# RWKV-7 scan: the triangular inverse in packed 32x32 blocks on quarters of the array, with kr and state read in place

**Trace summary.** The page is one execution under the profiler, slowest core; times in us unless marked ns, Lnnn a source line. Parts: engine busy times, 40 slices in busy tenths (PEclk is TensorE's granted clock), DMA queues, the critical chain, the costliest instruction groups (busy, mean ns, idle before and its releaser), DMA issues.

```text
span 861.5 us, 18064 instructions
## 1 busy us (share of the span) xinstructions
PE 797.0 (93%) x7652; PEld 696.2 (81%) x7652; DVE 661.8 (77%) x703; ACT 424.3 (49%) x622; POOL 128.1 (15%) x201
## 2 busy tenths in 40 slices
PE   2899999899989998999998989898989999999997
PEld 2699798788867787999997879885667999999975
DVE  5788988999877599999999475499864797545552
ACT  3376823555543644344444554348946544444441
POOL 8710003544621300000000032300000000000000
PEclk9899999999999999999999999999999999999999
DMA  9934244424260869999995467835005396555541
GB/s 348 342 111 150 93 155 147 142 102 133 74 218 2 310 246 349 350 381 383 376 361 198 156 198 221 245 100 196 2 1 174 129 333 235 180 177 190 195 147 49
DMA packets 71840, 170.20 MB, mean 198 GB/s; under 512 B 5433, under 2 KB 6737, under 8 KB 71761
## 3 DMA queue, kind: packets, MB, share of 16 engines
q1 hardware_dynamic: 68784, 160.75, 53.7%
q0 software_dynamic: 2416, 7.15, 2.8%
q10 hardware_dynamic: 560, 1.14, 0.4%
HBM read 166.42 MB, written 1.05 MB: 194 GB/s over the span
## 4 chain that ended last, share of the span: by engine, by line
PE 55%; DVE 35%; ACT 4%; issue 2%; DMA 2%; POOL 1%; SPq 0%; DVEq 0%; ACTq 0%; POOLq 0%
DVE wlo L1122 10%; DVE acc L1513 8%; PE ps L1903 5%; PE ps L1907 5%; PE ps L1905 5%; PE ps L1892 4%; PE ps L1895 4%; PE ps L1894 4%; DVE gt L1091 3%; PE ps L1798 3%; PE ps L1800 2%; PE ps L1801 2%; PE ps L2011 2%; PE ps L1774 2%; DMA raw<-in_ada_w_dram 2%
## 5 line engine op out<-in xcount | busy, mean ns | idle before, releaser
L1122 DVE TENSOR_TENSOR wlo<-raw,whi 128x2048 fp32r<-128x2048 f32 (+1 forms) x98 | 216.1, 2205 | 52.7 <-ACT whi L657 50.4
L657 ACT ACTIVATE whi<-raw 128x2048 fp32r<-128x2048 f32 (+1 forms) x98 | 179.3, 1841 | 156.4 <-DMA raw<-in_mlp_down_dram 91.0
L1892 PE MATMUL ps<-gboth,whi 128*128 128x256 f32 x512 | 145.1, 283 | 5.4 <-DVE wlo L1122 3.0
L1894 PE MATMUL ps<-gboth,whi 128*128 128x256 f32 x512 | 144.9, 283 | 0.0
L1895 PE MATMUL ps<-gboth,wlo 128*128 128x256 f32 x512 | 144.9, 283 | 0.0
L1903 PE MATMUL ps<-whi,hidhi 128*128 128x512 f32 x256 | 101.5, 397 | 6.9 <-DVE wlo L1122 6.9
L1892 PEld LDWEIGHTS ps<-gboth,whi 128*128 128x128 f32 x512 | 98.2, 192 | 7.5 <-issue 3.7
L1905 PE MATMUL ps<-whi,hidlo 128*128 128x512 f32 x256 | 100.2, 392 | 0.0
L1907 PE MATMUL ps<-wlo,hidhi 128*128 128x512 f32 x256 | 100.2, 391 | 0.0
L1894 PEld LDWEIGHTS ps<-gboth,whi 128*128 128x128 f32 x512 | 98.2, 192 | 0.3
L1895 PEld LDWEIGHTS ps<-gboth,wlo 128*128 128x128 f32 x512 | 98.2, 192 | 0.0
(11 more groups left out here) (382 smaller groups left out, 1618.5 us busy)
## 6 DMA issues: line engine op xcount, KB each, us to landing
raw<-in_mlp_up_dram SPq DMA_DIRECT2D x32, 1024.0 KB, 6.6
raw<-in_mlp_down_dram SPq DMA_DIRECT2D x32, 1024.0 KB, 5.8
raw<-in_ada_w_dram SPq DMA_DIRECT2D x24, 1024.0 KB, 5.5
late<-in_ada_w_dram SPq DMA_DIRECT2D x24, 1024.0 KB, 9.7
late<-in_kv_ada_w_dram SPq DMA_DIRECT2D x8, 1024.0 KB, 9.3
raw<-in_kv_w_dram SPq DMA_DIRECT2D x6, 1024.0 KB, 5.6
raw<-in_rw_k_dram SPq DMA_DIRECT2D x4, 1024.0 KB, 9.1
raw<-in_rw_r_dram SPq DMA_DIRECT2D x4, 1024.0 KB, 4.9
```

The lines of the kernel that those rows point to most:

```text
L657: ins = sc.activation(whi[i][:, ks, :], raw[i][:, :].rearrange("p (k n) -> p k n", k=4)[:, ks, :], ACT.Copy)
L1122: ins = dv.tensor_tensor(wlo[i][:, ks, :], raw[i][:, :].rearrange("p (k n) -> p k n", k=4)[:, ks, :], whi[i][:, ks, :].bitcast(F32), ALU.s ...
L1892: mm(out_, whi[b][:, k, cols], hi[:, k0 + k, :], start=(first and k == 0 and m % 2 == 0), stop=False, skip_group_check=True)
L1894: mm(out_, whi[b][:, k, cols], lo[:, k0 + k, :], start=False, stop=False, skip_group_check=True)
```

**Starting point.**

| | before |
|---|---|
| time, median of 3 runs | 863.41 us (862.85 to 865.55) |
| profiled execution: time, span | 863.23 us, 861.5 us |
| mean granted TensorE clock | 0.985 of full |
| busy over the span: PE, PEld, DVE, ACT, POOL | 797.0, 696.2, 661.8, 424.3, 128.1 us |
| the scan | about 150 to 262 us of the span |

**Reference program.**

```python
def step(state, inp):
    r_t, d_t, k_t, v_t, kk_t, a_t = inp
    sa = jnp.einsum('bhvk,bhk->bhv', state, -kk_t)
    state = (state * d_t[:, :, None, :] + sa[..., None] * (kk_t * a_t)[:, :, None, :]
             + v_t[..., None] * k_t[:, :, None, :])
    return state, jnp.einsum('bhvk,bhk->bhv', state, r_t)
...
_, y = lax.scan(step, s0, (tm(rf), tm(decay), tm(kf), tm(vf), tm(kk), tm(af)))
y = tm(y)
mean = jnp.mean(y, axis=-1, keepdims=True)
var = jnp.mean(jnp.square(y - mean), axis=-1, keepdims=True)
y = ((y - mean) * lax.rsqrt(var + GN_EPS)).reshape(B, S, D) * ln_g + ln_b
bonus = jnp.sum(rf * kf * r_k, axis=-1, keepdims=True) * vf
out = (y + bonus.reshape(B, S, D)) * g.astype(jnp.float32)
return out.astype(h.dtype) @ w_o
```

**Modification.** The inverse of each 64x64 matrix is kept as its two 32x32 diagonal blocks, packed: tt and zs hold 32 columns a head instead of 64, for both the inverse and its transpose. Levels 0 to 3 work inside the 32x32 blocks, each on its own quarter of the partitions (quarters); level 4 makes the off-diagonal block, which goes with the rest into a new full tile, partly filled by GpSimd (full_step). The prepared products go to two banks by kind (own head's rows, other head's rows), each masked by one VectorE product. The copies of kr and of the state are gone: w and y read krF and state (now two buffers) in place on 64 rows, and the parts of w, y and the new state that come from the values are products of their own (values_parts, y_values_step), accumulated in the same bank. zhi has another layout. The orders on all engines are written anew. The diff, cut:

```diff
-        knr = pair("knr", [P, KC, 2, 2, N], 32)
-        qb = pair("qb", [P, KC, 2, N], 40)
-        bkt = pair("bkt", [P, KC, 2, N], 44)
-        uv = pair("uv", [P, KC, 2, N], 48)
-        sv = pair("sv", [P, KC, 2, N], 52)
-        tt = pair("tt", [P, 2, 2, 4, N], 56)
-        xt_ = pair("xtr", [P, KC, N], 60)
-        xc = [at(f"xc{i}", [P, KC, N], F32, R + 72 + 2 * i) for i in range(2)]
-        zs = at("zs", [P, KC, N], F32, R + 76)
-        t0 = at("t0", [P, KC, N], F32, R + 82)
+        kx = pair("kx", [P, KC, 2, N], 32)
+        qx = pair("qx", [P, KC, P], 36)
+        bkt = pair("bkt", [P, KC, 2, N], 40)
+        uc = pair("uc", [P, KC, N], 44)
+        vc = pair("vc", [P, KC, N], 46)
+        tt = pair("tt", [P, 2, 4, N], 48)
+        full = pair("full", [P, KC, N], 50)
+        xc = [at(f"xc{i}", [P, KC, B], F32, R + 72 + i) for i in range(2)]
+        zs = at("zs", [P, KC, B], F32, R + 74)
+        t0 = at("t0", [P, KC, B], F32, R + 75)
         wc = at("wc", [P, KC, N], F32, R + 84)
-        state = at("state", [P, KC, N], F32, R + 86)
+        state = [at("state0", [P, KC, N], F32, R + 86), at("state1", [P, KC, N], F32, R + 82)]
...
+            for t in full:
+                for e in range(2):
+                    st.do(g.memset(t[64 * e + B:64 * e + N, :, 0:B], 0.0))
+
+            fullt = Tally(s_full)
+            def full_step(c, h):
+
+                js, par = slice(4 * h, 4 * h + 4), c % 2
+                pool.wait_ge(s_tt[h], 5 * c + 4)
+                if c >= 2:
+                    pool.wait_ge(s_u_ps, c - 1)
+                for e in range(2):
+                    rows = slice(64 * e, 64 * e + B)
+                    ins = g.tensor_copy(full[par][rows, js, 0:B], tt[par][rows, h, :, B:N])
+                    st.tell(ins, fullt) if e else st.do(ins)
 
...
             def level_blocks(c, h, level):
                 js = slice(4 * h, 4 * h + 4)
-                return g.tensor_tensor(xc[level % 2][:, js, :], xt_[c % 2][:, js, :],
-                                       lm[:, level, :].unsqueeze(1).to_broadcast([P, 4, N]), ALU.mult)
+                x = qx[c % 2][:, js, N + B:P] if level == 5 else qx[c % 2][:, js, N:N + B]
...
             begin_step(0, 0); level_step(0, 0, 1); level_step(0, 0, 2); begin_step(0, 1); level_step(0, 1, 1)
-            level_step(0, 0, 3); level_step(0, 1, 2); level_step(0, 1, 3); level_step(0, 0, 4); level_step(0, 1, 4)
-            level_step(0, 0, 5); level_step(0, 1, 5); begin_step(1, 0); begin_step(1, 1); level_step(1, 0, 1)
+            level_step(0, 1, 2); level_step(0, 0, 3); level_step(0, 1, 3); level_step(0, 1, 4); level_step(0, 0, 4)
+            level_step(0, 0, 5); level_step(0, 1, 5); begin_step(1, 0); begin_step(1, 1); full_step(0, 0); full_step(0, 1)
...
-            act.wait_ge(s_zeroed, 1)
-            def copy_step(c, h):
-
-                par = c % 2
-                act.wait_ge(s_kr, c + 1)
-                if c >= 2:
-                    act.wait_ge(s_y_ps, c - 1)
-                rows = slice(64 * h, 64 * h + 64)
-                sc.activation(knr[par][rows, :, h, :, :].rearrange("p j a t -> p j (a t)"),
-                              krF[rows, c, :, :, :].rearrange("p j a t -> p j (a t)"), ACT.Copy).then_inc(s_krc, 1)
-
+            act.wait_ge(s_kr, NCH)
+            act.wait_ge(s_kk, RK_DONE)
             def turn_step(c, h):
 
                 js = slice(4 * h, 4 * h + 4)
@@ -791,52 +790,40 @@
                 sc.activation(bkt[par][:, js, :, :].rearrange("p j e t -> p (j e t)"), bank(TURNED(c, h)), ACT.Copy)\
                   .then_inc(s_bkt, 1)
 
-            def values_step(c, h):
-
-                par = c % 2
+            def values_step(c):
+
                 act.wait_ge(s_v_ps, c + 1)
-                rows = slice(64 * (1 - h), 64 * (1 - h) + 64)
-                v = ps[rows, 4, :].rearrange("p (j t) -> p j t", j=KC)
-                sc.activation(sv[par][rows, :, h, :], v, ACT.Copy)
-                sc.activation(uv[par][rows, :, h, :], v, ACT.Copy).then_inc(s_v, 1)
+                if c >= 2:
+                    act.wait_ge(s_y_ps, c - 1)
+                sc.activation(vc[c % 2][:, :, :].rearrange("p j t -> p (j t)"), bank(4), ACT.Copy).then_inc(s_v, 1)
 
             def start_step(c, h):
 
                 par = c % 2
                 act.wait_ge(s_t_ps[h], c + 1)
-                sc.activation(tt[par][:, h, :, :, :].rearrange("p a j t -> p a (j t)"), ps[:, 2 * h:2 * h + 2, 0:256], ACT.Copy)\
-                  .then_inc(s_ts[h], 1)
+                sc.activation(tt[par][:, h, :, 0:N].rearrange("p j (a t) -> p a j t", a=2),
+                              ps[:, 2 * h:2 * h + 2, 0:P].rearrange("p a (j t) -> p a j t", j=4), ACT.Copy).then_inc(s_ts[h], 1)
 
             def z_step(c, h, level):
 
                 js = slice(4 * h, 4 * h + 4)
                 act.wait_ge(s_z_ps[h], 5 * c + level + 1)
-                sc.activation(zs[:, js, :].rearrange("p j t -> p (j t)"), bank(2 * h)[:, 0:256], ACT.Copy)\
+                sc.activation(zs[:, js, :].rearrange("p j t -> p (j t)"), bank(2 * h)[:, 0:P], ACT.Copy)\
                   .then_inc(s_zs[h], 1)
 
             def w_step(c):
 
-                act.wait_ge(s_w_ps, c + 1)
+                if c:
+                    act.wait_ge(s_w_ps, c)
+                else:
+                    act.wait_ge(s_parts, 1)
                 sc.activation(wc[:, :, :].rearrange("p j t -> p (j t)"), bank(6), ACT.Copy).then_inc(s_w, 1)
 
             def u_step(c):
 
                 par = c % 2
                 act.wait_ge(s_u_ps, c + 1)
-                for e in range(2):
-                    rows = slice(64 * e, 64 * e + 64)
-                    ins = sc.activation(uv[par][rows, :, e, :], ps[rows, 7, :].rearrange("p (j t) -> p j t", j=KC),
-                                        ACT.Copy, scale=-1.0)
-                ins.then_inc(s_u, 1)
-
-            def s_step(c):
-
-                par = c % 2
-                act.wait_ge(s_st, c + 1)
-                for e in range(2):
-                    rows = slice(64 * e, 64 * e + 64)
-                    ins = sc.activation(sv[1 - par][rows, :, e, :], state[rows, :, :], ACT.Copy)
-                ins.then_inc(s_state_sv, 1)
+                sc.activation(uc[par][:, :, :].rearrange("p j t -> p (j t)"), bank(6), ACT.Copy, scale=-1.0).then_inc(s_u, 1)
...
-            def prepared(c, h):
-                return bank(PREPARED(c, h), 2).rearrange("p (e j a t) -> p j e a t", j=4, e=2, a=2)
-
             def prep_step(c, h):
 
-                js = slice(4 * h, 4 * h + 4)
-                par = c % 2
-                v.wait_ge(s_prep_ps, 2 * c + h + 1)
-                for e in range(2):
-                    own = slice(64 * e, 64 * e + 64)
-                    ins = dv.tensor_copy(xt_[par][own, js, :], prepared(c, h)[own, :, e, 0, :])
-                    st.tell(ins, T["xt"]) if e else st.do(ins)
-
-            def mask_step(c, h, level):
-
-                js = slice(4 * h, 4 * h + 4)
-                par = c % 2
                 if c == 0:
                     v.wait_ge(s_const, ALL_MADE)
-                    v.wait_ge(s_zeroed, 1)
                 if c >= 2:
                     v.wait_ge(s_y_ps, c - 1)
                 v.wait_ge(s_prep_ps, 2 * c + h + 1)
-                e = level
-                own, other = slice(64 * e, 64 * e + 64), slice(64 * (1 - e), 64 * (1 - e) + 64)
-                st.do(dv.tensor_tensor(
-                    knr[par][other, js, e, :, :].rearrange("p j a t -> p j (a t)"),
-                    prepared(c, h)[other, :, e, :, :].rearrange("p j a t -> p j (a t)"),
-                    tri[other, :, :].rearrange("p a t -> p (a t)").unsqueeze(1).to_broadcast([64, 4, P]),
-                    ALU.mult))
-                ins = dv.tensor_tensor(qb[par][own, js, e, :], prepared(c, h)[own, :, e, 1, :],
-                                       tri[own, 1, :].unsqueeze(1).to_broadcast([64, 4, N]), ALU.mult)
-                st.tell(ins, T["knr"]) if e else st.do(ins)
+                st.tell(dv.tensor_tensor(qx[c % 2][:, 4 * h:4 * h + 4, :], four(bank(PREPARED(c, h))),
+                                         tri[:, 1:3, :].rearrange("p a t -> p (a t)").unsqueeze(1).to_broadcast([P, 4, P]),
+                                         ALU.mult), T["qx"])
+
+            def mask_step(c, h):
+
+                if c >= 2:
+                    v.wait_ge(s_y_ps, c - 1)
+                v.wait_ge(s_prep_ps, 2 * c + h + 1)
+                st.tell(dv.tensor_tensor(kx[c % 2][:, 4 * h:4 * h + 4, :, :].rearrange("p j a t -> p j (a t)"),
+                                         four(bank(PREPARED(c, h) + 1)),
+                                         tri[:, 0:2, :].rearrange("p a t -> p (a t)").unsqueeze(1).to_broadcast([P, 4, P]),
+                                         ALU.mult), T["kx"])
 
             def p_step(c, h, level):
 
-                par = c % 2
+                t = tt[c % 2][:, h, :, :]
```

(161 more changed lines are left out.)

**Predicted.** A level was bound by the longer of its round and the engines' queues, TensorE fullest; 0.3 (z), 0.1 (copy), 0.27 (add) over 20 levels save 14 us, added parts return 4 to 6: net 10 less, 853 us, range 842 to 864.

**Outcome.** Run time went up by 9.6%.

The changed kernel took 944.59 us (median of 4 runs, 942.58 to 947.25) against 863.13 us before: a ratio of 1.0958, 95% interval 1.089 to 1.1025. It is 81 us slower, where 10 us less was forecast. The profiled execution has a span of 945.5 us and a mean granted clock of 0.927.

The account below looks back on a forecast made before the run.

Parts of the forecast that it names:

- VectorE and ScalarE get shorter operations: Scan: add into inverse 687 ns to 0.42 us, copy of z 383 ns to 0.27 us; some 20 us off VectorE.
- A z step takes 0.35 us, a p step stays near 0.5: TensorE in the scan: z steps fall from 0.64 to about 0.35 us, p steps stay near 0.5; some 9 us saved.
- The strongest way to the other side: Scan's p step: issue-bound at 15 ns a record, doubled records cost 0.4 us a step; 870 us; chance of slower 0.11.
- Added products of y, w and the state, 6 us: Scan: y and state change split on 64 rows; about 32 more multiplications a chunk, costing 6 us together.

**Why the prediction was wrong.**

The forecast was 853 us, 10 less than before. The kernel took 945, 81 more. The main cause: the change cuts the products of the scan into smaller ones and so raises their number in TensorE's queue, 7,652 to 9,988 records in the program and as many weight loads, all of the surplus in the scan. TensorE, already the fullest engine there, then stood still at the borders of blocks of 256 instructions and spent more than half of the scan at half its clock. The scan grew from 117 to 200 us. The runs show it from both sides. The old kernel with the products of z and p in levels 0 to 3 doubled in number, and nothing else changed, took 911 us on 32x32 quarters and 915 us in the faster of two runs on the old 64x64 tiles, 49 and 54 us over before. The changed kernel, regrouped by tile shape, went from 927 to 886 us when half of its quarter products were left out.

What TensorE stood still for shows in the times of the packets that bring its instructions, 256 in each: all 13 pauses of 1 us or more in the changed kernel's scan end 1.2 to 1.7 us after such a packet has landed, and no two packets start less than 3.29 us apart in any kernel here. From 145 to 345 us there are 43 of them, where the old scan had 24. The 42 steps between the 43 make 138 us at 3.29 us each, an estimate of the least that the supply needs, and the whole scan had taken 117.

Point by point:

- **VectorE and ScalarE get shorter operations.** Right, and to the size: the add into the inverse took 421 ns instead of 687 (0.42 us was forecast), the copy of z 276 ns instead of 383 (0.27), and VectorE's busy time fell by 27 us (some 20). It was worth nothing: VectorE waited 28.7 us for TensorE ahead of these adds, and ScalarE 76.5 us ahead of the copies.
- **A z step takes 0.35 us, a p step stays near 0.5.** The durations were near: 32 records of z ran in 0.45 us at the full clock, 114 records of p in 1.35 us at the half one, 0.76 us for a step's 64. The step that failed is what was made of them: that a step's own duration is its whole price. With half of these products left out, each record gave back 29 ns, where it had run in 12. The sum had no term for the supply of instructions.
- **The strongest way to the other side** was put at 870 us, from an issue limit of 15 ns a record in the p step. No such limit appeared there. The limit was one level up, in the supply of blocks: with the products of start and prep regrouped by tile shape, TensorE stood still 40.8 us in the scan, up to 3.84 us at a time, after 127 records of products or about twice that. Before, it was 6.1 us.
- **Missing from the sum: start and prep.** The change mixes tiles of 64x64 with 32x32 in start, and 64x64 with 64x32 in prep, product by product. The changes of shape cost time: a start step took 3.3 us instead of 0.7 at the full clock, a prep step 2.4 instead of 1.16. Over 8 of each that is 21 and 10 us. Regrouping both by shape gave 17.5 us in all (944.6 to 927.1); start alone gave all of that (925.0 in one run), prep alone nothing (944.2 in one run), as the pauses took back what its steps gave. The two steps also have 512 of the 2,336 new records, 384 in prep and 128 in start.
- **Missing from the sum: the clock.** It was 1.00 in nearly all of the scan before, and I took it as given. It was 0.72 after. It fell in each kernel whose scan had more, smaller products or changes of shape: 0.90 with only shape changes added to the old kernel (35 us slower, of which the added steps themselves are 26), 0.83 and 0.79 with records doubled.
- **Added products of y, w and the state, 6 us.** Not measured alone. They are 288 records, 36 products a chunk where about 32 were forecast; at the 29 ns above that would be 8 us, an estimate.

What stays open is the split of the 81 us. At 0.72, 112 of 200 us were at half the clock; if TensorE set the pace in all of it, that is up to 56 us. The pauses are 19.5 us more than before, the mixed shapes 17.5 us by the run. These add to over 81, and overlap: with the shapes regrouped, the pauses grew by 15 us. Why the clock falls is not shown, and that the pauses do it is not either. It fell in the changed kernel behind a stretch of shape changes with no pause, it stayed at 0.50 there for 10 us without one later on, and in the old kernel with its products doubled on 64x64 tiles for 30 us (in the slower of its two runs).

**What to carry to other kernels.**

When a change cuts products into smaller tiles, count the instructions of TensorE per microsecond of the stage as a resource of its own: here 1,536 more records of short products (two for each float32 product) cost 49 us and, on the larger tiles, 54, which is 32 to 35 ns each, though inside a step such records ran in 12 at half the clock. The measure to hold them against is the packet: 256 instructions, half of them weight loads, and never less than 3.29 us from one to the next in these traces. Keep products of one tile shape together inside a step, since each change of shape cost about 0.14 us at the full clock ((0.41 - 0.13) / 2 for a head with two). And where TensorE is the fullest engine, narrower work for the engines that wait for it is worth nothing, unless TensorE's own queue gets shorter too.

**What I had not expected of the hardware.**

- Idle stretches of 1 to 4 us on TensorE in the middle of independent products, 256 instructions or a multiple apart, each of which ends 1.2 to 1.7 us after a 16 KB packet of the instruction queue has landed, also where nothing else is moved. The next packet starts only after TensorE has gone on, and no two start less than 3.29 us apart.
- The granted clock at 1.2 GHz for 30 us with TensorE busy 10.0 of every 10 us (in the slower run of the old kernel with its products doubled on 64x64 tiles), while products of 32 moving columns alternated with loads of 64x64 weights.
- A start step with 15 changes between 64x64 and 64x32 tiles took 3.9 us where it had taken 0.7, though the tiles differ in their columns alone.
